# The gates' projection in one piece at a step's end, in the stick-breaking phase of an encoder step

## The diff under test

The step's gates, which stood in two parts (one ahead of the turn of the attention weights, one after the second half of the keys' turn), stand in one part at the step's end.

```diff
-            def gates_part(s, half):
-                if s < len(share) and share[s]:
-                    p, k0, k1 = share[s]
-                    mid = (k0 + k1) // 2
-                    if half == 0 and mid > k0:
-                        gates(p, k0, mid)
-                    if half == 1:
-                        gates(p, mid, k1)
+            def gates_part(s):
+                if share[s]:
+                    gates(*share[s])
...
                 turn_k(s + 1, 0)
-                gates_part(s, 0)
                 if 0 <= s - LAG_T < N:
                     turn_a(s - LAG_T)
                 turn_k(s + 1, 1)
-                gates_part(s, 1)
+                gates_part(s)
```

## What the kernel has to compute

```python
qa, ka, va, ga, qb, kb, vb, gb, qc, gc, gm = jnp.split(rmsnorm(x, g) @ w_in, ...)

def stick_breaking(q, k, v, q_pos, k_pos):
    z = jnp.einsum('bqhd,bshd->bhqs', q, k) * (d ** -0.5)
    causal = (k_pos[None, :] < q_pos[:, None])[None, None]
    log_beta = jax.nn.log_sigmoid(z)
    log_rest = jnp.where(causal, jax.nn.log_sigmoid(-z), 0.0)
    suffix = lax.cumsum(log_rest, axis=3, reverse=True) - log_rest
    A = jnp.where(causal, jnp.exp(log_beta + suffix), 0.0)
    return jnp.einsum('bhqs,bshd->bqhd', A, v)

gate = jax.nn.sigmoid(gm.reshape(..., 3, 1024))   # used by the merge
```

## Where the time went without the edit

| what | value |
|---|---|
| median of 3 runs | 3321.41 us (3319.73 to 3322.67) |
| profiled execution | 3332.76 us, its span 3331.1 us |
| granted TensorE clock, mean | 0.941 |
| busy, TensorE / VectorE / ScalarE / GpSimd | 88% / 44% / 32% / 34% |
| gates' products (three lines) | 928 each, mean 411, 368 and 367 ns |
| turns of the keys | 1024, mean 283 ns |
| loads of cache keys | 64 of 1024 KB, 6.0 us to landing |

### One profiled run, no edit

The page is one execution under the profiler, slowest core; times in us unless marked ns, Lnnn a source line. Parts: engine busy times, 40 slices in busy tenths (PEclk is TensorE's granted clock), DMA queues, the critical chain, the costliest instruction groups (busy, mean ns, idle before and its releaser), DMA issues. The chain is left out here.

```text
span 3331.1 us, 50115 instructions
## 1 busy us (share of the span) xinstructions
PE 2936.2 (88%) x19627; PEld 2423.2 (73%) x19627; DVE 1478.0 (44%) x2133; ACT 1056.9 (32%) x1931; POOL 1119.7 (34%) x998
## 2 busy tenths in 40 slices
PE   4699999999957999699969996899958956999798
PEld 4688888888856888577747774677747734977687
DVE  4332222000003677467646773577646612433333
ACT  4351211111103444244423442344437823200221
POOL 3242331111114445245524453355525520433100
PEclk8899999999988999899989998899989967999899
DMA  5443332222154444764576447654546523644443
GB/s 174 145 174 103 131 125 71 70 74 68 58 133 135 155 147 165 205 221 150 172 213 224 162 162 194 211 181 151 175 116 186 168 70 97 219 164 160 161 140 112
DMA packets 402966, 495.12 MB, mean 149 GB/s; under 512 B 30128, under 2 KB 264240, under 8 KB 402384
## 3 DMA queue, kind: packets, MB, share of 16 engines
q1 hardware_dynamic: 368064, 382.08, 37.3%
q0 software_dynamic: 34704, 110.26, 9.1%
HBM read 368.65 MB, written 123.60 MB: 148 GB/s over the span
## 5 line engine op out<-in xcount | busy, mean ns | idle before, releaser
L401 PE MATMUL prj_bank<-hidden_hi,prj_w_hi 128*128 128x512 f32 (+2 forms) x1360 | 490.7, 361 | 13.0 <-DVE prj_w_lo L464 13.0
L403 PE MATMUL prj_bank<-hidden_hi,prj_w_lo 128*128 128x512 f32 (+2 forms) x1360 | 486.8, 358 | 0.0
L402 PE MATMUL prj_bank<-hidden_lo,prj_w_hi 128*128 128x512 f32 (+2 forms) x1360 | 486.5, 358 | 0.0
L1126 POOL TENSOR_TENSOR stk_beta<-stk_beta,stk_left 128x1024 f32<-128x1024 f32 (+4 forms) x160 | 276.1, 1726 | 540.9 <-DVE stk_left L1043 540.9
L839 PE MATMUL stk_g_bank<-hidden_hi,stk_w_hi 128*128 128x512 f32 (+2 forms) x928 | 381.7, 411 | 60.8 <-POOL stk_w_lo L1111 48.1
L840 PE MATMUL stk_g_bank<-hidden_lo,stk_w_hi 128*128 128x512 f32 (+2 forms) x928 | 341.3, 368 | 0.0
L841 PE MATMUL stk_g_bank<-hidden_hi,stk_w_lo 128*128 128x512 f32 (+2 forms) x928 | 340.9, 367 | 0.0
L987 ACT ACTIVATE stk_beta<-stk_z 128x1024 f32<-128x1024 f32 (+2 forms) x224 | 181.0, 808 | 365.6 <-PE stk_z L887 291.9
L1090 DVE COPY stk_a_t<-stk_turn_bank 128x512 f32<-128x512 f32 (+4 forms) x456 | 230.5, 546 | 145.7 <-PE stk_turn_bank L911 144.9
L401 PEld LDWEIGHTS prj_bank<-hidden_hi,prj_w_hi 128*128 128x128 f32 x1360 | 256.8, 189 | 44.5 <-DVE prj_w_lo L464 13.2
L403 PEld LDWEIGHTS prj_bank<-hidden_hi,prj_w_lo 128*128 128x128 f32 x1360 | 256.6, 189 | 32.3
(11 more groups left out here) (254 smaller groups left out, 5640.0 us busy)
## 6 DMA issues: line engine op xcount, KB each, us to landing
stk_kd<-in_cache_sb_k SPq DMA_DIRECT2D x64, 1024.0 KB, 6.0
stk_vd<-in_cache_sb_v SPq DMA_DIRECT2D x64, 1024.0 KB, 7.4
stk_w<-in_w_in SPq DMA_DIRECT2D x96, 512.0 KB, 3.8
scratch_zT<-stk_g_out POOLq DMA_DIRECT2D x72, 256.0 KB, 2.3
mrg_gate<-scratch_zT SPq DMA_DIRECT2D x24, 768.0 KB, 4.4
prj_w<-in_w_in SPq DMA_DIRECT2D x34, 512.0 KB, 3.8
scratch_zT<-prj_z POOLq DMA_DIRECT2D x48, 256.0 KB, 2.3
mrg_u_raw<-scratch_uT SPq DMA_DIRECT2D x9, 1024.0 KB, 9.3
```

The source lines that it names most:

```text
L401: pe.matmul(out, w_hi[u][:, k, :], hi[:, k, :], start=k == 0, stop=False)
L402: pe.matmul(out, w_hi[u][:, k, :], lo[:, k, :], start=False, stop=False)
L403: last = pe.matmul(out, w_lo[u][:, k, :], hi[:, k, :], start=False, stop=k == KC - 1)
L1126: pool.tensor_tensor(bt, bt, left[prompts.index(n) % 2][:, :, 1:keys + 1], ALU.mult).then_inc(a_done, 1)
```

## Timing with the edit

New time over old: 1.0054, so slower.

| | before | after |
|---|---|---|
| median | 3321.41 us | 3337.76 us |
| ratio of the means of 5 runs each, with 95% interval | | 1.0054 (1.0040 to 1.0069) |
| profiled execution, its span | 3332.76, 3331.1 us | 3341.27, 3339.6 us |
| first product of a gates' slice, mean | 411 ns | 391 ns |
| turns of the keys, mean | 283 ns | 289 ns |

The change makes the kernel about 16 us slower by the medians. From the first to the last turn of keys the traces differ by 10.0 us (1371.6 less 1361.6).

The account below looks back on a forecast made before the run. TensorE was taken as the bound in the stick phase. 26 us lost less 19 us gained made some 7 us (0.2%) longer: 3328 us predicted, range 3306 to 3346 us.

Parts of the forecast that it names:

- The bound: Stick phase: TensorE's queue runs nearly back to back, waits a few tens of us; saved time reaches the end almost fully.
- The loss: Cover lost between the halves of the turns: mean stall of 0.4 us over the cache's 64 blocks, 26 us lost.
- the stall: Second half of the turns, without gates before it, waits for ScalarE's copy out of that bank: about 0.3 us.
- A gate that VectorE multiplies: Blocks where VectorE has a gate to multiply, or ScalarE a gate bank to empty first: stall 0.5 to 0.9 us.
- The gain: TensorE: one switch into the gates less per step, 14 us over roughly 230 steps, plus 5 us of bank waits: 19 us.
- The part for the bank: Gates start later in their step, so of 12.6 us waited for the emptied bank about 5 us goes.
- The sum: Whole kernel: 26 us lost less 19 us gained, some 7 us or 0.2% longer; slower 0.42.
- The way to the other side: VectorE's scans begin 1.4 us sooner, stall 0.1 us a block, 6 us against 19 us gained: 3308 us; faster 0.25.

## Afterwards

### Why the prediction was right in direction and short in size

- **Main cause.** The change is slower because in the 64 steps that turn keys, the gates' products between the two halves of the turns had covered the copies of the first half out of PSUM, without which the second half may not begin. Without this cover TensorE waits. With the gates put back in two parts in these steps alone the kernel took 3309.33 us instead of 3337.76 us: the key steps cost 28.4 us. The weight loader's waits for the copies account for 25.7 us of it (42.1 us against 16.4 us).
- **The bound.** The prediction took TensorE's queue as the bound of the phase, with waits of a few tens of us in all. Its waits were more: those for the loads of keys alone were 83.1 us before. But these stayed nearly as they were (79.3 us after), and the lost time did reach the end: in the traces of before and after, with the waits for these loads left out, the 64 steps that turn keys became 28.7 us longer and the other steps 12.9 us shorter, together 15.8 us, and the medians differ by 16.4 us.
- **The loss.** It was estimated at 26 us, a mean of 0.4 us over 64 blocks, from one step's rows. The sum came out near that, and this was luck, for the loss is not 0.4 us in each block. The median key step took as long as before. The 20 key steps in which VectorE multiplies by the gate ahead of its copy took 18.7 us more (183.3 against 164.5 us), the other 44 together 6.2 us.
- **Whose copy is late.** The prediction read the stall off ScalarE's copy in one step of the kernel before: without the gates the second half of the turns would begin near 1516.5 and its last four near 1516.9, but that copy ended at 1517.16. (The halves that it calls the weights' turns there are the keys' turns.) A gate that VectorE multiplies it gave as a further case. It is mostly VectorE: after the change 35.7 us of the loader's waits are for VectorE's copies and 6.4 us for ScalarE's. The same step showed this already, as the first four turns of the second half need VectorE's copy, and this ended at 1517.06:

```profile
1516.38 0.68 DVE L1082 COPY stk_kd_t<-stk_z 128x512 f32<-128x512 f32 x1
```

By the prediction's own working that is a stall of more than 0.5 us, against 0.3 us by ScalarE's copy. In general VectorE's program puts the output sum and the multiply by the gate ahead of the copy. With the copy alone moved ahead of them, and the gates still in one part, the kernel took 3316.43 us, 21.3 us less, and the 20 key steps with a multiply fell from 183.3 to 159.8 us.

- **The gain.** It was put at 19 us: 14 us for one entry less into the gates in each of some 230 steps and 5 us of waiting for the emptied gate bank. By the traces this term was too large. By the kernel's `shares`, 204 steps had gates in two parts, and 59 of these turn keys, where the gain does not show. In the steps that turn no keys the traces show 12.9 us, the median step 0.05 us shorter. With the gates in one part everywhere but in the key steps the kernel was 13.4 us below the one before (3309.33 against 3322.76 us). The loader's idle entries show that a saved entry is paid for in part elsewhere: those into the gates fell by 30.5 us (33.7 to 3.2), but those into the turn of the attention weights, which now follows the output product, rose by 23.6 us (6.0 to 29.6). Net 6.9 us, half of the 14. The part for the bank was right: TensorE's waits for it between 1045 and 2440 us fell from 7.5 to 2.4 us.
- **The sum.** The forecast was 26 less 19, 7 us longer, 3328 us with a range to 3346 us. The runs give 28.4 less 13.4, 15 us, and 3337.76 us was measured: inside the range, at twice the distance. How much of the difference lies with either term the times alone do not settle: with one part in the key steps alone the kernel took 3358.16 us, from which the loss is 35.4 us and the gain 20.4 us. Each has an interval of some 5 to 7 us either way.
- **The way to the other side.** The prediction held it possible that VectorE would begin its scans sooner and so be free for the copies, with a stall of 0.1 us a block and 3308 us in all. VectorE did wait less for the turned attention weights: its idle time ahead of their copies fell from 144.9 to 18.5 us. The copies of the keys were late all the same; in the nine key steps that became longest against before (by 1.1 to 4.4 us), the output sum and the multiply stood ahead of them in VectorE's program.

### What to carry to other kernels

Work of TensorE between a write to a PSUM bank and the next write to it is cover for the copy out of that bank; before it is moved elsewhere, see what else stands ahead of that copy in the copying engine's program. A change that is applied to every step can be right for most and wrong for some: here one part of the gates gains about 13 us in the steps without keys and costs about 28 us in the 64 with them. A saved entry into one kind of work has to be counted net: here three quarters of the loader's idle time at the gates came back at the turns that took the freed place.

### What the runs showed of the hardware that was not expected

**The multiply by the gate takes from 0.29 to 3.05 us for one and the same shape.** In the trace of the changed kernel 40 of the 64 ran while one of GpSimd's elementwise operations did; they took 1.29 us in the mean, and each ended 0.14 to 0.19 us after GpSimd's (in one key step GpSimd from 1407.39 to 1409.39, VectorE from 1407.53 to 1409.54). Of the other 24, 22 took 0.29 us, and the two longest (2.91 and 3.05 us) ended as much after a GpSimd operation that began 0.39 and 0.48 us after them. The Trainium skill ("SBUF — State Buffer", section "SBUF: two separate sides") says that a VectorE operation with two SBUF inputs and a GpSimd operation that reads SBUF take one pair of ports in turn, each for its whole length. The ends of the 40 in this trace agree. Of the two longest the record shows VectorE's start first, and by that rule they would not have waited; why they did is open.

**A long wait of TensorE cost more than its length.** In one key step of the changed kernel TensorE stood still for 3.02 us, waiting for VectorE's copy; in the same step of the kernel before it was 1.64 us, and 0.78 us with that copy moved ahead in VectorE's program. Only behind the longest of these waits did the granted clock fall. Behind the wait of 1.64 us it was 1.00 (1414.4 to 1420.4 us of the kernel before). The stretches behind the two others, in the changed kernel and in the one with VectorE's copy ahead (start and end, length, busy time of TensorE, the weight loader, VectorE, ScalarE and GpSimd, granted clock, DMA share, GB/s):

```profile
1410.00:1416.00 6.00, 5.81 (x36) 5.40 (x40) 2.19 (x5) 0.93 (x3) 1.08 (x1) 0.72 0.65 189
```
```profile
1399.70:1405.70 6.00, 5.94 (x57) 4.80 (x58) 3.62 (x8) 0.60 (x1) 3.11 (x3) 1.00 0.51 163
```

A mean of 0.72 is a mixture of the two levels, 1.2 and 2.4 GHz, and 1.00 is 2.4 GHz throughout. The step's eight slices of gates took 4.31 us in the changed kernel (1411.25 to 1415.56) against 2.91 us with VectorE's copy ahead (1400.61 to 1403.52), so this wait cost at least 1.4 us more than it lasted. Over the stick phase as a whole this did not tell: from 1056 to 2400 us the mean granted clock was 0.96 before and after the change. The Trainium skill ("TensorE: Matmul & The Clock Gate", section "Part 1: The HAM clock gate") says that the clock follows how busy the engine has been; this step agrees.
